# A new order on all engines from the second norm to the second FFN, GpSimd held back at norms, and ten of sixteen low halves moved to it

## The chip, the cores and the metric

The kernel runs as one program on all 8 NeuronCores of one Trainium2 chip (two dies of four cores). Each core computes its own 128 tokens of the sequence with all weights; nothing is exchanged. The metric is device time in microseconds of the slowest core. A measurement of this kernel can tell a difference of about 2% from none.

## What is computed

A two-layer trunk on 1024 tokens and 16 meta tokens, width 1024, FFN width 2816 (11 groups of 256). Layer 0 is a gated linear recurrence, layer 1 a sliding-window attention with sinks over keys and values shared from layer 0's output:

```python
for layer in range(DEPTH):
    if layer < N_A:
        mix = hgrn2_mixer(h, w_in_a[layer], lb_all[layer], gnorm_a[layer], w_out_a[layer])
    else:
        mix = swa_sink_mixer(h, w_q_b[j], k_sh, v_sh, sinks_b[j], w_out_b[j],
                             bias_meta, bias_band, band_mask)
    h = layer_norm(ALPHA * h + mix, ln_gain[layer, 0], ln_bias[layer, 0])
    h = layer_norm(ALPHA * h + swiglu(h, w_ffn_in[layer], w_ffn_out[layer]),
                   ln_gain[layer, 1], ln_bias[layer, 1])
```

The four layer norms are numbered 0 to 3. "The second norm" is norm 1, behind the first FFN; norm 2 stands between the attention's output projection and the second FFN.

## The kernel before, in words

**Products in two halves.** Every large matrix product is made three times in fp32r: with the high half of the weights (WH) and their low half (WL), and with the high and the low half of the activations (XH, XL, both views of XB). Weights come in units of 128 x 1024 fp32 (512 KB); a unit is named by its matrix, as in.1.0.2 (layer 1, group 0, quarter 2 of the input projection) or out.0.1 here for layer 1's down projection, group 0, half 1. For each unit three things happen in turn: SP loads it into a raw buffer; ACT writes the high half (split_hi, L541); DVE (split_lo, L550) or GpSimd (split_pool, L560) subtracts and writes the low half. A raw buffer may be loaded again when its low half is made, and SP issues loads in one fixed order (stream, L515). Thirteen raw buffers and fourteen WH/WL places are there in the second FFN.

**Order.** Nothing is scheduled at run time. The order on each engine is written out by hand in functions (attn_tensor, attn_scalar, attn_vector, later_gpsimd, ffn_scalar, ffn_vector), and split_points() says at which named point of these functions how many units are split. Engines meet by semaphores; each engine runs its own list strictly in order, so whatever stands behind a waiting instruction waits too. lo_on_gpsimd() says which low halves GpSimd makes.

**A norm.** norm_half adds the product's bank to the residual rows R and takes statistics (L1299, L1302); norm_total; GpSimd raises the variance to -1/2 (norm_gpsimd, L1343); norm_rows applies mean and gain (L1329) and then scale and bias (L1335), each in two halves of 512 columns, all four with operands in SBUF. TensorE transposes R (norm_tensor, L1351), ACT copies the high half into XB (norm_scalar, L1360), DVE the low half (L1372). While TensorE waits for R at norm 2 it runs warm-up matmuls (keep_clock, L710).

**Attention.** For four batches of heads b: scores(b), DVE's logits (L1950, L1956), ACT's exps (L1869), DVE's over_total (the scaling L1965), turn(b) (transposes L1782, L1783), copies of the turned probabilities by ACT and DVE (L1878, L1972), attend(b) (L1799), copies of the result in two halves (attended), and out_b(b, hf), the output projection.

**Second FFN.** 11 steps j, each of 4 input units into a bank, silu on ACT (L1576), the product with the up half on DVE (product_of, L1634), two transposes on TensorE in the middle of the next step, and the two halves of the hidden rows (hidden: ACT L1568, DVE L1626), which the down projection of step j reads while step j+1's input product is done.

Of the kernel before, what the change touches and what calls it, by code (L numbers as in the profile page):

```python
# [20 lines left out]
ACT = mybir.ActivationFunctionType  # L21
# [247 lines left out]

POOL_FIRST = [0, 0, 0, 0, 1, 0, 0, 0, 1, 0, 0, 0, 0, 0, 0, 0, 0, 0, 1, 0, 0, 0, 0, 0, 0]  # L270


def lo_on_gpsimd(u):
# [9 lines left out]
    return n in (1, 2, 6) or n >= 12 and n % 4 == 3  # L283
# [7 lines left out]
def split_points():  # L291
# [63 lines left out]
def trunk(nc, A, out):  # L355
    ctx = ExitStack()
    with ctx:
# [1201 lines left out]
        def ffn_scalar(act, layer, norm):  # L1559
# [41 lines left out]
            else:  # L1601
                norm_scalar(act, norm, 0, ACC[0])
                split_hi(act, ("ob", 1, BATCHES - 1))
                for s, (j, t) in enumerate(steps):
                    if s > 0:
                        hidden(s - 1)
                        split_hi(act, ("turn", layer, j, t))
                    silu(s)
                    split_hi(act, ("in", layer, j, t))
# [9 lines left out]
        def ffn_vector(dve, layer, norm):  # L1619
# [49 lines left out]
            else:  # L1669
                norm_stats(dve, norm, 0)  # L1670
                norm_rows(dve, norm, 0)
                norm_split_vector(dve, norm, 0, ACC[0])
                split_lo(dve, ("norm", 2))
                for s, (j, t) in enumerate(steps):
                    if s > 0:
                        hidden(s - 1)
                        split_lo(dve, ("turn", layer, j, t))
                    product_of(s)
                    if s == 0:
                        split_lo(dve, ("ob", 1, BATCHES - 1))  # L1680
# [37 lines left out]
        def attn_tensor(pe):  # L1718
# [128 lines left out]
        def attn_scalar(act):  # L1847
# [47 lines left out]
            queries_turned(0)  # L1895
            norm_scalar(act, 1, 1, ACC[1])
            split_hi(act, ("queries", 2))
# [45 lines left out]
        def attn_vector(dve):  # L1943
# [37 lines left out]
            norm_stats(dve, 1, 1)  # L1981
            split_lo(dve, ("queries", 0))
            norm_rows(dve, 1, 1)
            split_lo(dve, ("queries", 1))
            split_lo(dve, ("queries", 2))
# [232 lines left out]
```

## Time and profile before

| what | us |
|---|---|
| runs (three) | 769.0, 698.84, 700.27; median 700.27 |
| profiled execution | 702.16 |
| its span, slowest core (5) | 699.3 |
| its span, fastest core (6) | 689.3 |
| TensorE busy | 672.8 (96%) |
| DVE / ACT / GpSimd busy | 461.2 / 355.7 / 171.4 |

A span goes from a core's first to its last instruction; the execution's own time has 2.9 us around the longest span. TensorE is busy nearly always, so the question is at which places it is idle or slow, and what it waits for there; the clock column gives the share of 2.4 GHz that TensorE was granted. One of the three runs, 769.0, was disturbed.

### The profile page before, as it was taken

The numbers are of one execution on the slowest core, as the hardware profiler recorded it, in microseconds if no ns is written. First come the engines' busy times: TensorE is split into PE (matmuls) and PEld (weight loads), VectorE is DVE, ScalarE is ACT, GpSimd is POOL, SyncE is SP. The second block draws the span as 40 slices with busy tenths as digits, with TensorE's granted clock in tenths as the row PEclk, the third lists the DMA queues.
The fourth block names the chain that finished last, engine by engine and source line by source line (L and its number), as shares of the span: only waits on it lengthen the run. The fifth ranks groups of instructions, "written<-read, shape, count | busy, mean of one in ns | idle before, by whom it ended". The sixth has DMA issues, their size and how long they took to land.

```text
span 699.3 us, 10885 instructions; the slowest of 8 cores (689.3 to 699.3 us)
## 1 busy us (share of the span) xinstructions
PE 672.8 (96%) x3416; PEld 547.8 (78%) x3416; DVE 461.2 (66%) x597; ACT 355.7 (51%) x517; POOL 171.4 (25%) x116
## 2 busy tenths in 40 slices
PE   7999999999999999999999999999998888999995
PEld 5687878888787778887677988999977667788884
DVE  4530377773731387767974778776775866988994
ACT  4641376545441466547433566544435674666660
POOL 0046530000245500003104000000028543444340
PEclk9999999999999999999999999999999997888887
DMA  8960379823540331248566996786636877999940
GB/s 254 284 201 31 122 125 149 214 95 121 154 148 30 121 121 61 91 150 257 186 201 175 263 300 214 246 254 212 190 90 174 230 232 208 311 343 330 322 171 30
DMA packets 35735, 129.54 MB, mean 185 GB/s; under 512 B 4080, under 2 KB 4288, under 8 KB 35680
## 3 DMA queue, kind: packets, MB, share of 16 engines
q1 hardware_dynamic: 32256, 116.73, 52.7%
q0 software_dynamic: 3008, 11.62, 9.2%
q10 hardware_dynamic: 416, 0.50, 0.3%
q8 instruction: 29, 0.48, 0.3%
q14 instruction: 26, 0.21, 0.1%
HBM read 124.50 MB, written 4.33 MB: 184 GB/s over the span
## 4 chain that ended last, share of the span: by engine, by line
PE 82%; DVE 7%; issue 4%; ACT 3%; DMA 2%; POOL 1%; DVEq 0%; SPq 0%; ACTq 0%; POOLq 0%
PE bank L579 16%; PE bank L580 15%; PE bank L581 15%; PE bank L1402 8%; PE bank L1505 5%; PE bank L1506 4%; PE bank L1507 4%; PE bank L1403 4%; DVE WL L550 3%; DMA raw<-in_weights 2%; PE bank L656 2%; PE bank L797 2%; ACT WH L541 1%; POOL WL L560 1%; PE bank L801 1%
## 5 line engine op out<-in xcount | busy, mean ns | idle before, releaser
L550 DVE TENSOR_TENSOR WL<-raw,WH 128x1024 fp32r<-128x1024 f32 x136 | 175.5, 1337 | 65.3 <-ACT WH L541 65.0
L541 ACT ACTIVATE WH<-raw 128x1024 fp32r<-128x1024 f32 x157 | 156.4, 1049 | 13.0 <-DMA raw<-in_weights 12.3
L579 PE MATMUL bank<-WH,XB 128*128 128x512 f32 (+1 forms) x264 | 110.6, 419 | 4.6 <-DVE WL L550 4.6
L580 PE MATMUL bank<-WL,XB 128*128 128x512 f32 (+1 forms) x264 | 107.8, 408 | 0.0
L581 PE MATMUL bank<-WH,XB 128*128 128x512 f32 (+1 forms) x264 | 107.7, 408 | 0.0
L579 PE MATMUL bank<-WH,XRH 128*128 128x512 f32 x224 | 90.3, 403 | 0.6 <-DVE WL L550 0.6
L550 DVE TENSOR_TENSOR XRL<-raw,XRH 128x1024 fp32r<-128x1024 f32 x28 | 35.8, 1285 | 80.8 <-ACT XRH L541 80.8
L580 PE MATMUL bank<-WL,XRH 128*128 128x512 f32 x224 | 88.8, 397 | 0.0
L581 PE MATMUL bank<-WH,XRL 128*128 128x512 f32 x224 | 88.8, 396 | 0.0
L1402 PE MATMUL bank<-XB,WH 128*128 128x416 f32 x288 | 87.3, 368 | 0.0
L1403 PE MATMUL bank<-XB,WL 128*128 128x208 f32 x288 | 74.3, 258 | 0.0
L560 POOL TENSOR_TENSOR WL<-raw,WH 128x1024 fp32r<-128x1024 f32 x21 | 55.8, 2666 | 59.7 <-ACT WH L541 59.6
L579 PEld LDWEIGHTS bank<-WH,XB 128*128 128x128 f32 (+1 forms) x264 | 49.4, 187 | 20.7 <-issue 7.4
L581 PEld LDWEIGHTS bank<-WH,XB 128*128 128x128 f32 (+1 forms) x264 | 49.3, 187 | 15.0
L580 PEld LDWEIGHTS bank<-WL,XB 128*128 128x128 f32 (+1 forms) x264 | 49.4, 187 | 13.5
L1403 PEld LDWEIGHTS bank<-XB,WL 128*128 128x128 f32 x288 | 55.0, 191 | 0.4
L1505 PE MATMUL bank<-WH,HWH 128*128 128x512 f32 (+1 forms) x132 | 54.5, 413 | 0.8 <-DVE HWL L1626 0.8
L1402 PEld LDWEIGHTS bank<-XB,WH 128*128 128x128 f32 x288 | 54.1, 188 | 1.2
L1506 PE MATMUL bank<-WL,HWH 128*128 128x512 f32 (+1 forms) x132 | 53.8, 407 | 0.0
L1507 PE MATMUL bank<-WH,HWL 128*128 128x512 f32 (+1 forms) x132 | 53.7, 407 | 0.0
L579 PEld LDWEIGHTS bank<-WH,XRH 128*128 128x128 f32 x224 | 42.2, 189 | 11.3 <-issue 1.8
L581 PEld LDWEIGHTS bank<-WH,XRL 128*128 128x128 f32 x224 | 42.2, 188 | 10.2
(225 smaller groups left out, 1079.3 us busy)
## 6 DMA issues: line engine op xcount, KB each, us to landing
raw<-in_weights SPq DMA_DIRECT2D x157, 512.0 KB, 6.2
raw<-in_hist SPq DMA_DIRECT2D x28, 512.0 KB, 4.7
bias_raw<-in_weights SPq DMA_DIRECT2D x15, 512.0 KB, 14.6
out_raw<-in_weights SPq DMA_DIRECT2D x8, 512.0 KB, 15.2
bias_scratch<-AO POOLq DMA_DIRECT2D x1, 3712.0 KB, 41.2
R<-in_weights SPq DMA_DIRECT2D x6, 512.0 KB, 13.5
side_raw<-in_weights SPq DMA_DIRECT2D x6, 512.0 KB, 13.7
gainB<-in_ln_gain POOLq DMA_DIRECT2D x4, 512.0 KB, 5.9
```

The source lines that it names most:

```text
L541: nc.scalar.activation(hi, raw_of(u), ACT.Copy).then_inc(hi_done, 1)
L550: nc.vector.tensor_tensor(lo, raw_of(u), hi.bitcast(F32), ALU.subtract)\
L560: nc.gpsimd.tensor_tensor(lo, raw_of(u), hi.bitcast(F32), ALU.subtract)\
L579: nc.tensor.matmul(to, sh, wh, start=one, stop=False)
L580: nc.tensor.matmul(to, sh, wl, start=False, stop=False)
L581: m = nc.tensor.matmul(to, sl, wh, start=False, stop=end)
L656: m = nc.tensor.matmul(bank[2][:, cols], FH[:, c, cols], VH[k % 2][:, cols], start=k == 0 and a == 0, stop=k == HIST - 1 and a == GROUP - ...
L1402: nc.tensor.matmul(bank[m][:, 0:2 * BOTH], WH[at][:, cols], XB[:, k, :], start=k == 0, stop=False)
L1403: return nc.tensor.matmul(bank[m][:, 0:BOTH], WL[at][:, cols], XB[:, k, 0:BOTH], start=False, stop=k == KT - 1)
L1505: nc.tensor.matmul(to, sh, wh, start=j == 0 and k == 0, stop=False)
L1506: nc.tensor.matmul(to, sh, wl, start=False, stop=False)
L1507: m = nc.tensor.matmul(to, sl, wh, start=False, stop=j == FG - 1 and k == 1)
```

## The change

From norm 1 on, the hand-written lists of TensorE, ACT, DVE and GpSimd are reordered, and a few splits move:

- lo_on_gpsimd: of the second FFN's first sixteen units GpSimd makes ten low halves (0.0, 0.1, 0.2, 1.0, 1.2, 1.3, out.0.1, 2.1, 2.2, out.1.1), before four (0.1, 0.2, 1.2, out.1.1). From the seventeenth on nothing changes.
- split_points: one unit more before norm 2 (batch 3), one fewer at norm 2.
- rows_ready: GpSimd waits, at norms, until DVE has written both halves of R before it makes more low halves or loads gain and bias.
- attention: scores(3) before attend(1), out_b(1,0) before turn(2), out_b(1,1) before attend(2); on ACT and DVE some copies, splits and the load of the activation table change places.
- second FFN, first steps: ACT makes the high halves of a step before silu, DVE makes the hidden rows' low half before some of the weights' low halves.

```diff
+POOL_SECOND = [1, 1, 1, 0, 1, 0, 1, 1, 0, 1, 0, 1, 1, 0, 0, 1]
...
-    return n in (1, 2, 6) or n >= 12 and n % 4 == 3
+    return POOL_SECOND[n] > 0 if n < len(POOL_SECOND) else n % 4 == 3
...
-        points.append((("batch", b), DONE[("values", 1)], [2, 0, 2, 1][b]))
+        points.append((("batch", b), DONE[("values", 1)], [2, 0, 2, 2][b]))
...
-    points.append((("norm", 2), DONE[("ob", 1, BATCHES - 2)], 6))
+    points.append((("norm", 2), DONE[("ob", 1, BATCHES - 2)], 5))
...
+                split_hi(act, ("in", 1, 0, 0))
+                silu(0)
+                hidden(0)
+                split_hi(act, ("turn", 1, 1, 0))
+                split_hi(act, ("in", 1, 1, 0))
+                silu(1)
+                hidden(1)
...
                 split_lo(dve, ("norm", 2))
...
+                product_of(0)
+                split_lo(dve, ("ob", 1, BATCHES - 1))
+                hidden(0)
+                split_lo(dve, ("in", 1, 0, 0))
+                split_lo(dve, ("turn", 1, 1, 0))
+                product_of(1)
+                split_lo(dve, ("in", 1, 1, 0))
+                hidden(1)
+                product_of(2)
...
             scores(2)
+            scores(3)
             attend(1)
-            scores(3)
             out_b(0, 0)
             out_b(0, 1)
+            out_b(1, 0)
             turn(2)
-            out_b(1, 0)
+            out_b(1, 1)
             attend(2)
             turn(3)
-            out_b(1, 1)
             attend(3)
...
+            norm_scalar(act, 1, 1, ACC[1])
+            split_hi(act, ("queries", 2))
             m.then_inc(a_snk, 1)
+            split_hi(act, ("qb", 1, 0))
             values_of(0)
+            queries_turned(0)
             keys(0)
-            split_hi(act, ("qb", 1, 0))
...
+            turned(3)
             attended(2)
-            turned(3)
+            nc.scalar.activation(set_row[0:1, 2:3], tiny[0:1, 0:1], ACT.Silu)
             attended(3)
-            nc.scalar.activation(set_row[0:1, 2:3], tiny[0:1, 0:1], ACT.Silu)
...
-            norm_split_vector(dve, 1, 1, ACC[1])
...
             nc.vector.tensor_scalar(QK[:, 512:1024], bank[1][:, :], HD ** -0.5, None, ALU.mult).then_inc(a_q, 1)
+            over_total(0)
...
+            def rows_ready(pool, i, t):
+
+                pool.wait_ge(n_y[i][t], 2)
+
+            def rows_second():
+                rows_used(2)
+                rows(3)
...
             norm_gpsimd(pool, 2, 0)
+            split_pool(pool, ("ob", 1, 0))
+            rows_ready(pool, 2, 0)
...
             split_pool(pool, ("norm", 2))
+            rows_second()
             split_pool(pool, ("ob", 1, BATCHES - 1))
```

**GpSimd from the end of attention into the second FFN.** Before (WH0 is ob.1.3, stat the norm's power, WH4 and WH5 in.1.0.1 and in.1.0.2):

```order
L560 TENSOR_TENSOR WL0<-raw4,WH0 128x1024
L1343 TENSOR_TENSOR stat<-stat,minus_half 128x1
L560 TENSOR_TENSOR WL4<-raw0,WH4 128x1024
L560 TENSOR_TENSOR WL5<-raw1,WH5 128x1024
L560 TENSOR_TENSOR WL2<-bias_raw,WH2 128x1024
L2018 DMA gainB<-in_ln_gain 128x1024
L2018 DMA biasB<-in_ln_bias 128x1024
L560 TENSOR_TENSOR WL4<-bias_raw,WH4 128x1024
L560 TENSOR_TENSOR WL9<-bias_raw,WH9 128x1024
```

Now (WH1 is in.1.0.0, WH8 in.1.1.0, WH10 in.1.1.3, WH6 out.0.1, WH11 in.1.2.1, WH12 in.1.2.2):

```order
L561 TENSOR_TENSOR WL1<-raw5,WH1 128x1024
L561 TENSOR_TENSOR WL4<-raw0,WH4 128x1024
L1344 TENSOR_TENSOR stat<-stat,minus_half 128x1
L561 TENSOR_TENSOR WL5<-raw1,WH5 128x1024
L561 TENSOR_TENSOR WL8<-bias_raw,WH8 128x1024
L561 TENSOR_TENSOR WL2<-bias_raw,WH2 128x1024
L2039 DMA gainB<-in_ln_gain 128x1024
L2039 DMA biasB<-in_ln_bias 128x1024
L561 TENSOR_TENSOR WL10<-raw3,WH10 128x1024
L561 TENSOR_TENSOR WL6<-side_raw,WH6 128x1024
L561 TENSOR_TENSOR WL11<-raw5,WH11 128x1024
L561 TENSOR_TENSOR WL12<-raw0,WH12 128x1024
```

Two low halves stand ahead of the norm's power (the first was DVE's), and four that were DVE's stand behind the gain and bias loads; between the power and WL5 lies the new wait, which is no row.

**DVE at the head of the second FFN.** Before (HB is the product with silu, HWL0 the hidden rows' low half):

```order
L1634 TENSOR_TENSOR HB0<-bank0,G2 128x256
L550 TENSOR_TENSOR WL10<-raw3,WH10 128x1024
L550 TENSOR_TENSOR WL3<-R1,WH3 128x1024
L550 TENSOR_TENSOR WL6<-side_raw,WH6 128x1024
L550 TENSOR_TENSOR WL0<-raw4,WH0 128x1024
L550 TENSOR_TENSOR WL11<-raw5,WH11 128x1024
L1626 TENSOR_TENSOR HWL0<-bank2,HWH0 128x2x128
L550 TENSOR_TENSOR WL12<-raw0,WH12 128x1024
L550 TENSOR_TENSOR WL13<-raw1,WH13 128x1024
L550 TENSOR_TENSOR WL1<-raw2,WH1 128x1024
L1634 TENSOR_TENSOR HB1<-bank1,G2 128x256
```

Now:

```order
L1644 TENSOR_TENSOR HB0<-bank0,G2 128x256
L551 TENSOR_TENSOR WL3<-R1,WH3 128x1024
L1636 TENSOR_TENSOR HWL0<-bank2,HWH0 128x2x128
L551 TENSOR_TENSOR WL0<-raw4,WH0 128x1024
L551 TENSOR_TENSOR WL13<-raw1,WH13 128x1024
L551 TENSOR_TENSOR WL1<-raw2,WH1 128x1024
L1644 TENSOR_TENSOR HB1<-bank1,G2 128x256
```

Four low halves left this stretch, and the hidden rows' low half stands behind one weight's low half instead of five.

**TensorE in attention, after the first attend.** Before:

```order
L1799 MATMUL bank<-G,VV 64x256 x2
L1769 MATMUL bank<-KA,QA 128x208 x4
L1799 MATMUL bank<-QK,VV 64x256 x4
L1769 MATMUL bank<-KA,QA 128x208 x4
L579 MATMUL bank<-WH,YH 128x512
```

Now:

```order
L1820 MATMUL bank<-G,VV 64x256 x2
L1790 MATMUL bank<-KA,QA 128x208 x8
L1820 MATMUL bank<-QK,VV 64x256 x4
L580 MATMUL bank<-WH,YH 128x512
L581 MATMUL bank<-WL,YH 128x512
```

Both remaining score products (KA, QA) stand ahead of attend(1) (QK, VV), with the output projection right behind it.

## Rows read from the trace of the kernel before

**Rows 1.** The list of cores: span and mean granted clock.

```profile
core 2: 699.2 us, clock 0.965
...
core 5: 699.3 us, clock 0.963
core 6: 689.3 us, clock 0.996
```

**Rows 2.** TensorE's waits, core 5, 480 to 700 us: total, times, longest.

```profile
PE bank L1351 <- DVE R L1335: 4.3, 4, 3.0
PE bank L1782 <- DVE QK L1993: 0.9, 1, 0.9
PE bank L1505 <- DVE HWL L1626: 0.8, 1, 0.8
PE bank L1782 <- DVE PR L1965: 0.8, 1, 0.8
PE bank L1754 <- POOL WL L560: 0.7, 1, 0.7
```

**Rows 3.** Timeline of TensorE, core 5, around norm 2: start, duration, instruction.

```profile
571.38 3.62 PE L710 MATMUL bank<-const 128*128 128x256 f32 x16
...
582.12 0.99 PE L579 MATMUL bank<-WH,XB 128*128 128x512 f32 x1
...
586.04 0.39 PE L579 MATMUL bank<-WH,XB 128*128 128x512 f32 x1
...
586.74 0.39 PE L579 MATMUL bank<-WH,XB 128*128 128x512 f32 x1
...
588.21 0.43 PE L579 MATMUL bank<-WH,XB 128*128 128x512 f32 x1
...
589.00 0.43 PE L579 MATMUL bank<-WH,XB 128*128 128x512 f32 x1
```

**Rows 4.** The same timeline in core 2.

```profile
573.50 3.62 PE L710 MATMUL bank<-const 128*128 128x256 f32 x16
...
583.58 0.58 PE L579 MATMUL bank<-WH,XB 128*128 128x512 f32 x1
```

**Rows 5.** Timeline of DVE, core 5.

```profile
513.78 1.42 DVE L1335 SCALAR_TENSOR_TENSOR R<-R,stat,biasB 128x512 f32<-128x512 f32 x2
...
544.00 3.09 DVE L1965 TENSOR_SCALAR PR<-PR,sm 128x208 f32<-128x208 f32 x4
...
547.89 1.04 DVE L1965 TENSOR_SCALAR PR<-PR,sm 128x208 f32<-128x208 f32 x4
...
575.02 5.57 DVE L1335 SCALAR_TENSOR_TENSOR R<-R,stat,biasB 128x512 f32<-128x512 f32 x2
580.52 0.68 DVE L1372 TENSOR_TENSOR XB<-bank,XB 128x512 fp32r<-128x512 f32 x1
...
584.36 2.35 DVE L550 TENSOR_TENSOR WL<-bias_raw,WH 128x1024 fp32r<-128x1024 f32 x2
...
600.62 4.20 DVE L550 TENSOR_TENSOR WL<-out_raw,WH 128x1024 fp32r<-128x1024 f32 x2
```

**Rows 6.** Timeline of GpSimd (POOL), core 5.

```profile
539.15 7.12 POOL L560 TENSOR_TENSOR WL<-raw,WH 128x1024 fp32r<-128x1024 f32 x3 [1.90 <-ACT WH L541]
...
574.83 5.22 POOL L560 TENSOR_TENSOR WL<-raw,WH 128x1024 fp32r<-128x1024 f32 x2
...
582.76 0.60 POOL L2018 DMA_DIRECT2D gainB<-in_ln_gain  x1
...
598.10 4.51 POOL L560 TENSOR_TENSOR WL<-bias_raw,WH 128x1024 fp32r<-128x1024 f32 x1 [14.22 <-ACT WH L541]
```

**Rows 7.** Stretches of core 5: busy (count) by engine, clock, DMA share, GB/s.

```profile
584.00:586.00 2.00, 2.00 (x6) 1.58 (x6) 2.00 (x3) 0.41 (x1) 0.00 (x0) 0.57 0.83 219
...
600.00:625.00 25.00, 25.00 (x100) 20.69 (x99) 22.30 (x18) 14.27 (x20) 10.77 (x4) 0.81 0.99 326
```

**Rows 8.** The same for core 2 around norm 2.

```profile
576.00:586.00 10.00, 5.75 (x30) 4.44 (x29) 9.03 (x7) 3.54 (x5) 10.00 (x6) 1.00 0.36 107
```

More of the change, by code:

```diff
@@ L1603, in ffn_scalar @@
                 split_hi(act, ("ob", 1, BATCHES - 1))
[L1604 to L1607, printed above, removed]
+                split_hi(act, ("in", 1, 0, 0))
[5 more added lines that the diff above has]
+                hidden(1)
+                split_hi(act, ("turn", 1, 2, 0))
+                silu(2)
+                split_hi(act, ("in", 1, 2, 0))
+                for s, (j, t) in enumerate(steps[3:], 3):
+                    hidden(s - 1)
+                    split_hi(act, ("turn", layer, j, t))
                     silu(s)
@@ L1669, in ffn_vector @@
             else:
-                norm_stats(dve, norm, 0)
-                norm_rows(dve, norm, 0)
-                norm_split_vector(dve, norm, 0, ACC[0])
-                split_lo(dve, ("norm", 2))
[L1674 to L1677, printed above, removed]
+                norm_half(dve, 2, 0, 0)
+                norm_half(dve, 2, 0, 1)
+                norm_total(dve, 2, 0)
+                norm_rows(dve, 2, 0)
+                norm_split_half(dve, 2, 0, ACC[0], 0)
+                norm_split_half(dve, 2, 0, ACC[0], 1)
+                split_lo(dve, ("norm", 2))
+                product_of(0)
[7 more added lines that the diff above has]
+                product_of(2)
+                split_lo(dve, ("turn", 1, 2, 0))
+                split_lo(dve, ("in", 1, 2, 0))
+                for s, (j, t) in enumerate(steps[3:], 3):
+                    hidden(s - 1)
+                    split_lo(dve, ("turn", layer, j, t))
                     product_of(s)
-                    if s == 0:
-                        split_lo(dve, ("ob", 1, BATCHES - 1))
                     split_lo(dve, ("in", layer, j, t))
@@ L2001, in attn_vector @@
             over_total(2)
+            split_lo(dve, ("batch", 2))
             turned(2)
             over_total(3)
-            split_lo(dve, ("batch", 2))
             turned(3)
-            attended(2)
-            attended(3)
             split_lo(dve, ("batch", 3))
             split_lo(dve, ("ob", 1, 0))
+            attended(2)
             split_lo(dve, ("ob", 1, 1))
             split_lo(dve, ("ob", 1, 2))
+            attended(3)
         def later_gpsimd(pool):
@@ L2045, in ffn_splits @@
                     rows(1)
-                for s, (j, t) in enumerate(STEPS[1]) if layer == 1 else []:
-                    if s > 0:
-                        split_pool(pool, ("turn", layer, j, t))
-                    if s == 1:
-                        rows_used(2)
-                        rows(3)
-                    split_pool(pool, ("in", layer, j, t))
                 if layer == 0:
@@ L2058, in ffn_splits @@
                             norm_gpsimd(pool, 1, 0)
+                            rows_ready(pool, 1, 0)
                         split_pool(pool, ("wide", j))
@@ L2071, in later_gpsimd @@
             norm_gpsimd(pool, 0, 1)
+            rows_ready(pool, 0, 1)
             for n in range(8):
@@ L2079, in later_gpsimd @@
             rows_used(1)
+            split_pool(pool, ("queries", 2))
+            split_pool(pool, ("qb", 1, 0))
+            rows_ready(pool, 1, 1)
             rows(2)
-            for point in [("queries", 2), ("qb", 1, 0)]:
-                split_pool(pool, point)
-            for b in range(BATCHES):
-                split_pool(pool, ("batch", b))
-            for b in range(BATCHES - 1):
-                split_pool(pool, ("ob", 1, b))
+            split_pool(pool, ("batch", 0))
+            split_pool(pool, ("batch", 1))
+            split_pool(pool, ("batch", 2))
+            split_pool(pool, ("batch", 3))
             norm_gpsimd(pool, 2, 0)
+            split_pool(pool, ("ob", 1, 0))
+            rows_ready(pool, 2, 0)
+            split_pool(pool, ("ob", 1, 1))
+            split_pool(pool, ("ob", 1, 2))
             split_pool(pool, ("norm", 2))
+            rows_second()
             split_pool(pool, ("ob", 1, BATCHES - 1))
-            ffn_splits(1)
+            split_pool(pool, ("in", 1, 0, 0))
+            split_pool(pool, ("turn", 1, 1, 0))
+            split_pool(pool, ("in", 1, 1, 0))
+            split_pool(pool, ("turn", 1, 2, 0))
+            split_pool(pool, ("in", 1, 2, 0))
+            for j in range(3, FG):
+                split_pool(pool, ("turn", 1, j, 0))
+                split_pool(pool, ("in", 1, j, 0))
             norm_gpsimd(pool, 3, 0)
```

9 lines of the change are left out of this document (3 added, 6 removed).

## The prediction

> **What bounds the kernel now.** I read the list of cores first, then TensorE's waits, and last the timelines of four engines around one norm. The cores differ: core 5 took 699.3 us, core 2 took 699.2, core 6 with a clock of 0.996 took 689.3 [rows 1]. The time is that of the slowest core, so the reader should ask what cores 2 and 5 lose.
>
> TensorE's waits after 480 us are few [rows 2]: 4.3 us in all in front of transposes of the residual rows R, 3.0 of it in one, and single waits of 0.7 to 0.9 us. In the whole second FFN there is one wait, 0.8 us before the first product with the down projection. Matmuls there are back to back, at a granted clock of 0.81 of 2.4 GHz [rows 7]: three take 0.79 us (588.21 to 589.00) where they took 0.70 us at full clock (586.04 to 586.74) [rows 3]. So this stretch is TensorE's, and no reordering elsewhere makes it shorter; what can be won is ahead of it and at its head. Here lies the largest piece: the warm-up matmuls begin at 571.38 and the FFN's first product at 582.12, 10.7 us later, for 8 short transposes [rows 3].
>
> Why this takes so long is in the rows of DVE and GpSimd. The last step of a norm, two SCALAR_TENSOR_TENSOR of L1335, takes 1.42 us at 513.78, where GpSimd is idle, and 5.57 us at 575.02 [rows 5], where GpSimd runs two low halves from 574.83 on (5.22 us) [rows 6]. It is the same with the scaling of a softmax: L1965 takes 3.09 us at 544.00 beside GpSimd's three low halves (539.15 to 546.27) and 1.04 us at 547.89 without [rows 5, 6]. And it holds the other way round: a low half on GpSimd takes about 2.4 us, but 4.51 us at 598.10 while DVE makes its own (L550), and the two L550 at 600.62 then take 4.20 us where two at 584.36 took 2.35 [rows 5, 6]. So operations that read two inputs from SBUF, or scale SBUF rows, exclude GpSimd's and are excluded by them; those that read a bank (L1372, 0.68 us at 580.52 beside GpSimd) are not.
>
> **The change, part by part.** I count from W, the start of the warm-up matmuls (571.38 in core 5).
>
> (1) *Attention.* Low half kv.3, for which TensorE waits 0.7 us at the values [rows 2], no longer meets a DVE low half, as that now stands behind the two low halves of the norm: 0.7 us gained. ACT makes the high halves of three ob units before the values instead of after the keys; GpSimd follows from about 535 and ends near 542.5, before the softmax scaling at 544. That one falls from 3.09 to 1.04 us, and the copy of the second query half (0.7 us) moves ahead of it. The first transposes of the probabilities lose their wait of 0.9 us [rows 2]. Then scores(3) moves before attend(1), and out_b(1,0) before turn(2): work of 1.4 us (six matmuls at 0.23) fills the wait of 0.8 us for PR [rows 2]. Against that, out_b(1,1) no longer stands between turn(3) and attend(3), where TensorE must now wait for the copies of the probabilities out of their banks, about 0.7 us (as L1372's 0.68 [rows 5]) and the signals around it: 0.8 to 1.1 us, of which I take 0.8. Sum: -0.7 -0.9 -0.8 +0.8 = -1.6 us. Bounds: -2.4 (nothing new is waited for) and +0.7 (a low half of GpSimd, 2.3 us, gets in between the four L1965 ahead of turn(3)).
>
> The activation table load, 1.3 us on ACT, now stands before the last attended copy; that copy is wanted only after two out_b of 1.4 us each, so it costs nothing while attend(3) ends 2.8 us before it is wanted, and at most 1 us if not. The DMAs of gain and bias for norm 2 now go out behind three low halves, near 543; norm 2 wants them at W+2.3, near 572. Free.
>
> (2) *The second attention-layer norm.* rows_ready keeps GpSimd waiting until R is written. Queued behind this wait on GpSimd are the low halves in.1.0.2, 1.0, 1.2, then the gain and bias DMAs, then 1.3. The two L1335 take 1.42 us instead of 5.57, so R is ready at W+4.4 and W+5.1 instead of W+6.4 and W+9.2 (575.02 and 5.57 more). The warm-up still ends at W+3.6. First transposes at W+4.5, 0.5 long; a copy to the high half and one to the low half of 0.7 us each, as L1372 [rows 5]; 0.2 us at each of three hand-overs, my estimate; so the product can start at about W+6.9, instead of W+10.7 in core 5 [rows 3] and W+10.1 in core 2 [rows 4]. Gain: 3.2 us in core 2, 3.8 in core 5. Bounds: 1.3 us (the part of the 4.3 us of waits beyond the one of 3.0, if the copies queue) and 4.1, the whole excess of L1335.
>
> The granted clock of core 5 is 0.57 at 584 to 586, after 3.0 us without work; core 2, as long between warm-up and product, kept 1.00 [rows 3, 4, 7, 8]. With 0.9 us of idle time I expect no fall in any core. In core 5 the first nine matmuls of the product ran from 582.12 to 586.04, 1.3 us for each three against 0.70 [rows 3]: 1.8 us more to gain there, nothing in core 2. As core 2 was as slow, this does not move the slowest core. The Trainium skill (TensorE: Matmul & The Clock Gate, Part 1) says that idle time brings the array to 1.2 GHz; core 2's row shows that it need not.
>
> (3) *The head of the second FFN.* Ten of sixteen low halves go to GpSimd, four before. Two of them (in.1.0.0, 0.1) are made before the norm, while DVE and GpSimd have room. The other eight lie in a stretch where DVE makes its own. Since the two exclude each other, I lay them out in one row, with 2.3 us for GpSimd's and 1.13 for DVE's (2.35 for two [rows 5]), alternating: 0.2* to W+7.5, 0.3 to 8.6, 1.0* to 10.9, 1.1 to 12.0, 1.2* to 14.3; two DMA issues of 0.6 us each on GpSimd [rows 6], meanwhile DVE's out.0.0; 1.3* to 17.8; 2.0 to 18.9; out.0.1* to 21.2; 2.3 to 22.3; 2.1* to 24.7; o1.0 to 25.8; 2.2* to 28.1; 3.0 to 29.2; out.1.1* to 31.5; 3.1 to 32.6; and only then DVE's hidden(1). TensorE wants, at 1.39 us a unit and 1.58 once the clock is 0.81: 1.2 at W+16.0, 1.3 at 17.5 (wait 0.3), out.0.1 at 19.4 (wait 1.8), 2.2 at 27.9 (0.2), out(1) with hidden(1) at 31.3 (1.7). Sum 4.0 us of new waits, against the 0.8 us that goes [rows 2]: +3.2 us. Bounds: -0.8 (GpSimd always wins its turn and nothing is late) and +7.2 (six halves moved, each holding DVE off for 2.4 instead of 1.2 us, all of it on the path; 6 x 1.2). I take the laid-out sum, as both kinds of stall stand in the rows. SP's queue gains here: a raw buffer is free when its low half is made, that of in.1.0.1 at W+1 instead of W+6, so the loads run about 4 us ahead and give no wait. From step 3 on the assignment and order are those of before, and TensorE had no wait there in core 5.
>
> On the order of turns I weigh a rule. At 598.10 GpSimd was passed over by DVE for two low halves before its turn came (4.51 us) [rows 6]. The Trainium skill (SBUF — State Buffer, Who interferes with whom) says that whoever issues first holds the shared ports for the whole instruction and the other "fully blocks"; by it GpSimd would get the next turn, as in my layout. By the row, each passing adds 1.13 us to GpSimd's next half, and out.0.1 would come at 22.3: 2.9 us of wait in place of 1.8.
>
> **Sum.** Core 2: -1.6 -3.2 +3.2 = -1.6 us, from 699.2 to 697.6. Core 5: -1.6 -3.8 -1.8 +3.2 = -4.0, to 695.3. The slowest falls from 699.3 to 697.6: -1.7 us. The profiled execution took 702.16 us, 2.9 more than its span, and would take 700.5; the median of the runs was 700.27, 1.9 below it, which gives 698.6 us.
>
> **Rivals.** *A, nothing late at the head.* GpSimd finishes each half before TensorE asks. Then (3) gives -0.8 and the slowest core -1.6 -3.2 -0.8 = -5.6: 694.7 us. For it: the halves out.0.1 and 2.1 miss by under 2 us. Against: 28 us of GpSimd and DVE work in 26 us.
> *B, slower: the exclusion is the bound.* Place: low halves out.0.1 and hidden(1). If (3) exceeds 4.8 us, what (1) and (2) bring is used up; at its bound of +7.2 the sum is -1.6 -3.2 +7.2 = +2.4: 702.7 us. For it: DVE passes GpSimd over; DVE is 22.3 us busy of 25 in core 5's steady part [rows 7], so a backlog drains slowly.
> *C, the lower clock comes earlier.* Core 5's clock went to 0.81 between 586.74 and 588.21, about 5 us after the product began [rows 3]. The Trainium skill (TensorE: Matmul & The Clock Gate, Part 1) describes a peak-current limit at 13/16 of the clock for a whole die; the rows show 0.81, but not in core 6, whose mean clock is 0.996 [rows 1]. If the fall follows the work's start and not the hour, 4.8 us of it move from full clock to 0.81, 0.9 us: 699.5 us.
> *D, the change doesn't do what it says*: ACT or DVE queue ahead of rows_ready so that L1335 still meets a low half. in.1.0.1 ends at W+1.1, L1329 starts at W+2.3, so only a late half could. Then (2) gives 1 us and the time is 700.8.
>
> **How the numbers follow.** Forecast 0.4 (own range 697 to 700.3), A 0.25, B 0.15, C 0.12, D 0.08. A measurement of this kernel tells about 2%, 14 us; no case reaches it in either direction. The range goes from below A (one more us if attention brings its bound) to B's bound: 693.5 to 702.5. Same 0.96; 0.02 on either side for something that I haven't seen.
>
> **What would show it.** After: L1335 at norm 2 in 1.4 us and no GpSimd row beside it; 7 us from warm-up to first product; no clock of 0.5 in core 5; L1965 for batch 0 in 1.0 us; a new wait before attend(3) of about 1 us; waits on GpSimd's or DVE's low halves at out(0) and out(1), some 4 us together. I am wrong if out(0) starts without a wait, or if those waits add up to over 5 us.

## The result, and the profile after

The changed kernel takes 705.96 us (median of 6 runs, 703.75 to 710.29); the kernel before takes 700.51 (median of 6, 698.84 at best). The ratio is 1.0078, with a 95% interval of 1.0056 to 1.0101: slower by 5.5 us, where I had predicted 1.7 us faster and a range that ended at 702.5. That is under the 2% that a measurement of this kernel can tell from none, but the interval leaves out equality. The profiled execution took 706.24 us. Medians here and below take in all runs, while ratios and means over cores leave out those, like the one of 769.0 us and two of e10's four, in which the cores of a die had a much lower mean clock than in the rest.

The list of cores after (span and mean granted clock), to be read beside [rows 1]:

```profile
core 2: 698.0 us, clock 0.989
...
core 4: 704.4 us, clock 0.980
core 5: 699.5 us, clock 0.987
core 6: 698.9 us, clock 0.984
```

Core 2 is 1.2 us faster than it was and core 5 the same; core 6, which had kept its clock before, is 9.6 us slower. (Core 2 reached the first query turn, the transposes of the queries behind norm 1, 1.0 us earlier than before, at 527.4 against 528.4 us; from there to TensorE's end it took 163.3 us both times.) The reader should see two things in the second column: no core has the mean of 0.963 to 0.968 that six cores had before, and none has core 6's 0.996 either.

TensorE's waits after 480 us, core 2 (total, times, longest), beside [rows 2]:

```profile
PE bank L1506 <- DVE HWL L1636: 11.4, 5, 8.7
PE bank L1352 <- DVE R L1336: 3.5, 3, 2.3
PE bank L1820 <- DVE QK L1993: 1.1, 1, 1.1
```

One wait of 8.7 us stands ahead of out(0) (L1506). It is there in every core (8.6 or 8.7 us). Whom it waits for is told by the timelines. DVE, core 2, from norm 2 on (start, duration, instruction, count), beside [rows 5]:

```profile
576.09 1.41 DVE L1336 SCALAR_TENSOR_TENSOR R<-R,stat,biasB 128x512 f32<-128x512 f32 x2
...
580.32 3.23 DVE L551 TENSOR_TENSOR WL<-raw,WH 128x1024 fp32r<-128x1024 f32 x1
583.47 3.42 DVE L551 TENSOR_TENSOR WL<-bias_raw,WH 128x1024 fp32r<-128x1024 f32 x1
586.81 0.41 DVE L1644 TENSOR_TENSOR HB<-bank,G 128x256 f32<-128x256 f32 x1
587.14 12.49 DVE L551 TENSOR_TENSOR WL<-R,WH 128x1024 fp32r<-128x1024 f32 x1
599.56 0.41 DVE L1636 TENSOR_TENSOR HWL<-bank,HWH 128x256 fp32r<-128x256 f32 x1
```

GpSimd in the same stretch, beside [rows 6]:

```profile
577.71 2.38 POOL L561 TENSOR_TENSOR WL<-raw,WH 128x1024 fp32r<-128x1024 f32 x1 [1.79 <-DVE R L1336]
580.03 5.77 POOL L561 TENSOR_TENSOR WL<-bias_raw,WH 128x1024 fp32r<-128x1024 f32 x2
585.74 0.60 POOL L2039 DMA_DIRECT2D gainB<-in_ln_gain  x1
586.34 0.53 POOL L2039 DMA_DIRECT2D biasB<-in_ln_bias  x1
586.88 2.41 POOL L561 TENSOR_TENSOR WL<-raw,WH 128x1024 fp32r<-128x1024 f32 x1
589.25 2.41 POOL L561 TENSOR_TENSOR WL<-side_raw,WH 128x1024 fp32r<-128x1024 f32 x1
591.61 4.64 POOL L561 TENSOR_TENSOR WL<-raw,WH 128x1024 fp32r<-128x1024 f32 x2
596.22 2.33 POOL L561 TENSOR_TENSOR WL<-bias_raw,WH 128x1024 fp32r<-128x1024 f32 x1
```

DVE's low half out.1.0.0, some 1.2 us of work, was issued at 587.14 and ended at 599.63, 1.1 us behind the last of five GpSimd low halves that ran from 586.88 to 598.55 without a gap. Behind it on DVE stands the low half of the hidden product (L1636), and for that TensorE waits. All eight cores have such an operation of 12.5 us. Seven us earlier the same two kinds of operation took turns: 3.23 and 3.42 us on DVE, 5.77 for two on GpSimd, one wait of about 1 us each. GpSimd's rows differ in one point: directly ahead of the five stand the two DMA issues of gain and bias.

Stretches of core 2 (busy time and count of TensorE, its weight load, DVE, ACT, GpSimd; then clock, DMA share, GB/s), beside [rows 7, 8]:

```profile
590.00:600.00 10.00, 1.64 (x8) 0.99 (x6) 10.00 (x3) 5.30 (x7) 8.55 (x4) 0.71 0.98 267
600.00:612.00 12.00, 11.67 (x44) 9.39 (x45) 6.46 (x8) 3.73 (x6) 1.31 (x1) 0.82 0.88 296
612.00:640.00 28.00, 26.37 (x116) 20.59 (x115) 27.59 (x21) 19.84 (x26) 12.27 (x5) 1.00 1.00 332
```

TensorE does 1.64 us of work in ten, and its clock falls to half in the wait and for some 4 us behind it (0.71 and 0.82 as means of the stretches). Then it is granted the full clock until TensorE's work ends, in all eight cores, where six had 0.81 before (core 5's in [rows 7]).

A smaller loss stands at norm 1's second tile. DVE and GpSimd there, core 2 after:

```profile
528.02 5.67 DVE L1336 SCALAR_TENSOR_TENSOR R<-R,stat,biasB 80x512 f32<-80x512 f32 x2
```
```profile
527.98 11.30 POOL L561 TENSOR_TENSOR WL<-raw,WH 128x1024 fp32r<-128x1024 f32 x4
```

The pair of L1336 takes 5.67 us, one turn lost for each of the two. Before, the first took 2.9 and the second 0.74 in core 2, and it was the same in core 5:

```profile
526.91 3.57 DVE L1335 SCALAR_TENSOR_TENSOR R<-R,stat,biasB 80x512 f32<-80x512 f32 x2
```

After, TensorE waits 2.3 us for the second, and in six cores its clock falls to half for some 3.4 to 6.8 us there.

### The profile page after: what moved, and what is told of

Its sections match the earlier page's. It is cut to its first block, busy times and chain, and to the rows that moved or that the text cites. A ratio compares the mean times of both kernels' runs of the same rounds, so it can differ in the third digit from the quotient of the medians.

```text
span 704.4 us, 10889 instructions; the slowest of 8 cores (698.0 to 704.4 us)
## 1 busy us (share of the span) xinstructions
PE 667.3 (95%) x3416; PEld 540.6 (77%) x3416; DVE 467.3 (66%) x591; ACT 355.1 (50%) x517; POOL 181.3 (26%) x122
## 4 chain that ended last, share of the span: by engine, by line
PE 80%; DVE 8%; issue 4%; DMA 3%; ACT 3%; DVEq 0%; SPq 0%; ACTq 0%
PE bank L580 15%; PE bank L582 14%; PE bank L581 14%; PE bank L1403 8%; PE bank L1506 5%; PE bank L1507 4%; PE bank L1508 4%; PE bank L1404 4%; DVE WL L551 3%; ACT WH L542 2%; PE bank L657 2%; PE bank L798 2%; DMA out_raw<-in_weights 2%; DMA raw<-in_weights 1%; DMA raw<-in_x 1%
## 5 line engine op out<-in xcount | busy, mean ns | idle before, releaser
L580 PE MATMUL bank<-WH,XB 128*128 128x512 f32 (+1 forms) x264 | 107.4, 407 | 5.2 <-DVE WL L551 5.1
L582 PE MATMUL bank<-WH,XB 128*128 128x512 f32 (+1 forms) x264 | 104.9, 397 | 0.0
L581 PE MATMUL bank<-WL,XB 128*128 128x512 f32 (+1 forms) x264 | 104.6, 396 | 0.0
L551 DVE TENSOR_TENSOR XRL<-raw,XRH 128x1024 fp32r<-128x1024 f32 x28 | 37.3, 1338 | 79.3 <-ACT XRH L542 79.3
L561 POOL TENSOR_TENSOR WL<-raw,WH 128x1024 fp32r<-128x1024 f32 x25 | 63.6, 2558 | 65.1 <-ACT WH L542 63.2
L1506 PE MATMUL bank<-WH,HWH 128*128 128x512 f32 (+1 forms) x132 | 54.1, 410 | 11.5 <-DVE HWL L1636 11.5
L580 PEld LDWEIGHTS bank<-WH,XB 128*128 128x128 f32 (+1 forms) x264 | 47.2, 179 | 21.8 <-issue 8.7
L582 PEld LDWEIGHTS bank<-WH,XB 128*128 128x128 f32 (+1 forms) x264 | 46.9, 178 | 15.1
L581 PEld LDWEIGHTS bank<-WL,XB 128*128 128x128 f32 (+1 forms) x264 | 47.2, 179 | 13.4
## 6 DMA issues: line engine op xcount, KB each, us to landing
out_raw<-in_weights SPq DMA_DIRECT2D x8, 512.0 KB, 10.7
```

What stands on the lines that cost most here:

```text
L551: nc.vector.tensor_tensor(lo, raw_of(u), hi.bitcast(F32), ALU.subtract)\
L561: nc.gpsimd.tensor_tensor(lo, raw_of(u), hi.bitcast(F32), ALU.subtract)\
L580: nc.tensor.matmul(to, sh, wh, start=one, stop=False)
L581: nc.tensor.matmul(to, sh, wl, start=False, stop=False)
L582: m = nc.tensor.matmul(to, sl, wh, start=False, stop=end)
L1506: nc.tensor.matmul(to, sh, wh, start=j == 0 and k == 0, stop=False)
```

## The experiments

All ratios are against the kernel before, run on the same chip. Four chips saw them (e1 to e4, e5 to e8, e9 and e10, e11 and e12), so kernels from different chips are compared by their ratios and by the traces. As the time is that of the slowest of eight cores and some cores run at 0.81, I also give, from the lists of cores, the mean span of the cores whose mean clock was above 0.975 ("full-clock cores"). Before: 692.9 us for these, 697.9 for the others, which are 194 of 224 on the first of these chips; on the others the full-clock cores of before took 691.8 (8 of 56), 692.9 (22 of 88) and 693.9 (54 of 56). After: 699.8 us, all 48 at full clock, on a chip of its own. So full-clock cores of before alone differ by 2.1 us from chip to chip, which is the margin for any such comparison across chips.

**e1: a hold ahead of GpSimd's second of the five.**

```diff
             split_pool(pool, ("ob", 1, BATCHES - 1))
+            pool.wait_ge(lo_done, LO_COUNT[UNIT_NO[("out", 1, 0, 0)]])
             split_pool(pool, ("in", 1, 0, 0))
```

> After, with one wait added: GpSimd starts its low halves of in(1) of the second FFN only when VectorE has made the low half of out.1.0.0. Theory S (five GpSimd low halves issued back to back keep VectorE's operation out): that low half on VectorE falls from 12.5 us to under 3.5, TensorE's wait ahead of out(0) from 8.7 us to under 2.5, and the time from the first product of this FFN to TensorE's end from 111.5 us to 104 to 108; the median lies 3 to 7 us under the changed kernel's. If the lower clock of 0.81 returns once the gap is gone, that time stays at 107 to 108 (as before) and the gain at 3 to 4. Rival: GpSimd's work comes too late by the 3 us of the hold, and the wait moves to in(1) or out(1) in full: the sum of waits stays at about 9 us, and the median within 1 us of the changed kernel's.

Measured: 701.16 us, ratio 0.9981 (0.9959 to 1.0003). The hold stands in fact behind the first of the five (in.1.1.3). Core 2's row for out.1.0.0:

```profile
588.71 3.24 DVE L551 TENSOR_TENSOR WL<-R,WH 128x1024 fp32r<-128x1024 f32 x1
```

The waits for the hidden product's low half fall from 11.4 to 1.7 us in core 2 (2.6 us for HB and 1.5 for a low half of GpSimd's are new), the stretch from the first product to TensorE's end from 111.3 to 105.0. Full-clock cores: 692.9 us. The waits at the head, of all three kinds, fall from 11.4 to 5.8 us: the stall is the loss, as theory S had it and the rival had not; the four GpSimd low halves behind the hold ran back to back and in turns with DVE's, which speaks against theory S.

**e2: the DMA issues behind the run.**

```diff
             split_pool(pool, ("norm", 2))
-            rows_second()
             split_pool(pool, ("ob", 1, BATCHES - 1))
             ...
             split_pool(pool, ("in", 1, 1, 0))
+            rows_second()
```

> After, with GpSimd's DMA issues of the next gain and bias rows moved from just ahead of the five low halves to just behind them. Rival L (those DMA issues, which ended 0.01 us ahead of the first of the five, are what keeps VectorE out): VectorE's out.1.0.0 takes 3.5 us at most, the wait at out(0) is under 2.5 us, the median 3 to 7 us under the changed kernel's. Theory S (back-to-back low halves do it): VectorE's operation still takes 9 us or more, the wait at out(0) is 7 to 9 us, and the median is within 1 us of the changed kernel's.

Measured: 701.95 us, ratio 0.9981 (0.9960 to 1.0003). DVE's rows in core 2:

```profile
586.13 3.08 DVE L551 TENSOR_TENSOR WL<-R,WH 128x1024 fp32r<-128x1024 f32 x1
589.13 0.41 DVE L1636 TENSOR_TENSOR HWL<-bank,HWH 128x256 fp32r<-128x256 f32 x1
589.47 9.76 DVE L551 TENSOR_TENSOR WL<-raw,WH 128x1024 fp32r<-128x1024 f32 x3
```

Theory S falls: the five low halves follow each other as before, without a gap, and no operation of DVE takes over 3.43 us. The longest wait ahead of out(0) is 2.0. Only the place of two DMA issues of 0.6 and 0.5 us was changed. Full-clock cores: 693.2 us, 6.6 below the changed kernel's.

**e3: five low halves on GpSimd, not ten** (the ones in the table POOL_SECOND at 0, 1, 2, 6 and 15 alone).

> After, but five of the first sixteen low halves of the second FFN on GpSimd and not ten (0.0, 0.1, 0.2, 1.2 and out.1.1 of the first third); the order on all engines stays. Theory S: no run of five is left, so no VectorE low half there takes over 4 us and no wait of TensorE ahead of out(0) passes 3 us; but VectorE has some 5 low halves of 0.6 to 1.2 us more to make, so up to 3 us of small waits stand at in(1) to out(1). Sum: median 2 to 6 us under the changed kernel's. Rival (VectorE's own work is the bound of the head, whoever makes the halves): the wait moves but keeps 6 us or more, median within 1 us of the changed kernel's.

Measured: 700.51 us, ratio 0.9976 (0.9958 to 0.9993); no DVE low half in the second FFN of cores 2 and 5 over 3.43 us. In core 2 the waits for the hidden product's low half are gone from the list, and one of 1.0 us on HB is left. No run stands behind the DMA issues here, and the stall is gone, which agrees with both theories. Full-clock cores take 691.5 us and the others 696.0, which is 1.7 and 2.4 us less than in e2 on the same chip.

**e4: the hold at norm 2 alone, in the kernel before.**

```diff
             norm_gpsimd(pool, 2, 0)
+            pool.wait_ge(n_y[2][0], 2)
```

> The kernel before, with one edit of the change alone: GpSimd waits at norm 2 until both of VectorE's normalised halves are written, ahead of its low halves. My step 2: the pair of L1335 falls from 5.6 to 1.4 us and the stretch from warm-up to first product from 10.1 to 10.7 us to 7 to 8; the median is 2 to 4 us under that of before, if nothing later takes it back. Rival: GpSimd's low halves of in(0) then come 3 us later and the head of the FFN waits for them, within 1 us of before. Rival 2: with the product stretch started without the gap, the lower clock of 0.81 sets in as before or earlier, and takes nothing or up to 1 us.

Measured: 699.65 us, ratio 0.9947 (0.9924 to 0.9970): 3.7 us by the ratio, with an interval of 2.1 to 5.3; step 2 of the prediction had 3.2 in core 2 and 3.8 in core 5. The row:

```profile
578.53 1.41 DVE L1335 SCALAR_TENSOR_TENSOR R<-R,stat,biasB 128x512 f32<-128x512 f32 x2
```

Warm-up to first product is 7.0 us in core 2. But the way of the gain is not the one that I had in mind. Full-clock cores take 692.4 us, 0.5 less than before, and the others 696.6, 1.3 less; what moved is how many there are: 14 of 72 have the lower clock, where 194 of 224 had. The stretch from the first product to the end grew in the full-clock cores of the profiled run to 103.6 to 108.6 us, from 100.8 and 103.3 in cores 6 and 7 before, and in cores 0 and 1, at 0.81 both times, to 110.0 from 108.1. So most of what norm 2 gives is lost again behind it. In core 2 of this kernel 58.9% of the chain that ended last, from 575 us on, is transfers of weights into raw.

**e5 and e6: the DMA issues one step earlier, and within the run.** Each has one of the two added lines; the remarks behind them are mine.

```diff
             rows_ready(pool, 2, 0)
             ...
+            rows_second()                      # e5
             split_pool(pool, ("norm", 2))
-            rows_second()
             split_pool(pool, ("ob", 1, BATCHES - 1))
             split_pool(pool, ("in", 1, 0, 0))
+            rows_second()                      # e6
```

> After, with GpSimd's two DMA issues of the next gain and bias rows one step earlier: right behind the wait of norm 2, so that the run of low halves behind them is eight long and begins at in.1.0.2. Theory L (a run of GpSimd low halves that starts directly behind a DMA issue keeps VectorE's low halves out until the run pauses): VectorE's first low half behind norm 2 (in.1.0.3), which took 3.2 us, takes over 12 us, and TensorE waits over 8 us in in(0) or in(1); out.1.0.0 is no longer the long one. Rival (it is the place in the program, say the unit out.1.0.0 or the buffers there, and not the DMA issue): out.1.0.0 takes 12.5 us again and in.1.0.3 stays at 3.2.

> After, with the same two DMA issues inside the run of five, behind its third low half (in.1.2.1), so that two low halves follow directly. Theory L: VectorE and GpSimd take turns until the issues (3.4 us for each low half on either), and then one VectorE low half is held through the two that follow: 4.5 to 6 us, none over 7. Rival (place or phase alone): 12.5 us as in the changed kernel, or no low half of VectorE over 3.5 us at all.

Measured: 711.38 us (before 703.15) and 705.96 us, one run each. DVE and GpSimd in e5, core 2:

```profile
580.60 13.98 DVE L551 TENSOR_TENSOR WL<-raw,WH 128x1024 fp32r<-128x1024 f32 x1
```
```profile
578.99 0.53 POOL L2039 DMA_DIRECT2D biasB<-in_ln_bias  x1
579.54 2.42 POOL L561 TENSOR_TENSOR WL<-raw,WH 128x1024 fp32r<-128x1024 f32 x1
...
591.17 2.33 POOL L561 TENSOR_TENSOR WL<-raw,WH 128x1024 fp32r<-128x1024 f32 x1
```

In e6, DVE (two operations in the row: one of 3.42 us and then one of 5.84, issued at 597.98) and GpSimd:

```profile
594.64 9.18 DVE L551 TENSOR_TENSOR WL<-raw,WH 128x1024 fp32r<-128x1024 f32 x2
```
```profile
597.51 0.53 POOL L2039 DMA_DIRECT2D biasB<-in_ln_bias  x1
598.05 2.39 POOL L561 TENSOR_TENSOR WL<-raw,WH 128x1024 fp32r<-128x1024 f32 x1
600.39 2.34 POOL L561 TENSOR_TENSOR WL<-bias_raw,WH 128x1024 fp32r<-128x1024 f32 x1
```

Both are as theory L had it. The long operation goes where the DMA issues go, to another unit and another buffer, and it lasts as long as the run behind them: six low halves 13.98 us, five 12.49, two 5.84 (in e5 I had expected eight in a row, but GpSimd came to a pause behind the sixth). All eight cores show it, each within 0.02 us of these figures. In e6 DVE's operation was even issued 0.07 us ahead of the first of the two low halves that it waited for, while GpSimd was at its DMA issue. In e5 TensorE waits 10.7 us at one place of in(0) or in(1).

**e7: also a hold at norm 1.** e2, and:

```diff
             norm_gpsimd(pool, 1, 1)
+            rows_ready(pool, 1, 1)
             split_pool(pool, ("queries", 1))
```

> The loads late as in e2, and one more edit: at norm 1's second tile GpSimd waits for both of VectorE's normalised halves ahead of its low halves of the queries stage, where the changed kernel's two took 2.92 and 2.83 us and TensorE waited 2.3. Theory: the two fall to 0.75 us each, the stretch from the first query turn to the values products goes from 6.7 us to 3.7 to 4.2, the clock's fall to 0.5 just behind it is gone, and all that follows up to norm 2 is 3 to 5 us earlier. What the end gets of it depends on the second FFN. Theory T (its transfers of weights set its end wherever the clock is full, since their pace there is the limit): at most 1.5 us of the gain reaches the median, against e2. Rival (TensorE's own work sets the end): 3 to 4.5 us of it reaches the median.

Measured: 697.25 us, ratio 0.9915 (0.9884 to 0.9946). Waits of TensorE, core 2, and the pair at norm 1:

```profile
PE bank L1506 <- DVE HWL L1636: 3.0, 4, 1.5
PE bank L1481 <- DVE HB L1644: 2.3, 1, 2.3
...
PE bank L1775 <- POOL WL L561: 1.0, 1, 1.0
PE bank L1506 <- POOL WL L561: 1.0, 1, 1.0
```
```profile
526.66 1.41 DVE L1336 SCALAR_TENSOR_TENSOR R<-R,stat,biasB 80x512 f32<-80x512 f32 x2
```

First query turn to values is 3.7 us where it was 6.7 (core 2), and no core's clock falls there. Its ratio is 0.66% below e2's, or 4.6 us; full-clock cores take 690.2 us, 1.6 less than before on this chip, where e2's took 0.3 more than before on its own. So some 2 us reach the end in such cores and more in the median, and theory T, by which it could be 1.5 at most, falls in the form that I gave it; but this compares two chips, and the 1.9 us of the full-clock cores lie within what chips differ by.

**e8: both edits, and the table of e3.**

> As e7, and with five of the first sixteen low halves on GpSimd and not ten. Theory T: cores at full clock end where their weight transfers let them, as in e7, within 1.5 us; cores at 0.81 are bound by TensorE and gain what the head gains; the median of all lies within 1.5 us of e7. Rival (GpSimd's larger share slows VectorE through the head, and the head's waits are the loss): 2 to 4 us under e7.

Measured: 695.43 us, ratio 0.9892 (0.9863 to 0.9920). This is below both kernels, the one before by 7.6 us. Full-clock cores take 690.7 us, as in e7 (690.2); 2 of 32 have the lower clock, against 10 of 32 in e7. So beside the two other edits the split of the low halves made the work in such cores no faster, where e3 against e2 had shown 1.7 us; the difference from e7, which is within the intervals, would be one of clock.

**e9: the old order in the second FFN**, with both holds and the new attention order (the three loops over the steps as before, the old rule for GpSimd's share, norm 2's place in the list of splits as before).

> As e7 up to norm 2 (the changed kernel's attention order and both holds, at norm 1 and at norm 2), but the second FFN in the old order on all three engines, with the old split of the low halves and the loads of gain and bias where they were before. Theory: the gain of e7 and e8 against before (5.9 and 7.6 us) comes from what lies ahead of the first product of the second FFN (1.8 us in attention and 3.2 at norm 2) and the new order in the FFN adds nothing: the median is within 1.5 us of e8. Rival: the new order of the FFN's head carries part of the gain: 2 to 3.5 us above e8, with over 3 us of waits on VectorE's halves ahead of out(0).

Measured: 702.47 us, ratio 0.9998 (0.9983 to 1.0013). My expectation failed, but not as the rival had it. A wait that no other kernel has, core 2:

```profile
PE bank L580 <- DVE YL L1982: 3.5, 1, 3.5
```

With the old split, in.1.0.0's low half is DVE's and stands ahead of attended(3), which the new attention order has moved behind the splits. Values to warm-up takes 44.4 us in core 2 against 39.6 in e7, with the clock at half for a while, and full-clock cores take 696.5 (before there: 692.9).

**e10: e8 once more.**

> The kernel of e8 once more, word for word, on one chip with e9: its median is 6 to 9 us under the kernel before, as it was, if the result of e8 is to be relied on.

Measured: 696.10 and 697.26 us, 5.5 to 6.7 under the 702.8 of the kernel before. That agrees with e8 at its lower end; there is no interval.

**e11: e9 with the new split ahead of norm 2** (in.1.0.0 on GpSimd, the changed kernel's places of the splits; the FFN in the old order).

> As e9 (the second FFN in the old order on all engines), but with in.1.0.0's low half on GpSimd and the places of the splits ahead of norm 2 as in the changed kernel, so that VectorE writes attended(3)'s tile without that low half ahead of it. Theory: e9 lost its gain in that one place (TensorE waited 3.5 us for that tile, and the stretch from values to warm-up went from 39.6 to 44.9 us); here the stretch is 39.6 again, and since the order of the FFN itself is worth little, the median is 695 to 698.5 us. Rival: the old order of the FFN costs as such: the stretch from the first product to TensorE's end is 3 us or more longer than e8's 106, and the median 699 to 702.

Measured: 695.56 us, ratio 0.9935 (0.9914 to 0.9956), on a chip where the kernel before took 700.78 and 54 of its 56 cores had the full clock. Values to warm-up is 39.6 us, and full-clock cores take 690.4, as in e7 and e8, and 3.5 less than before there. So the new order within the second FFN is worth nothing that can be measured in full-clock cores; what pays lies ahead of it. For cores at 0.81 it is not shown, as only 2 of e11's 48 had that clock. And the gain of 0.65% is there without any change of clock.

**e12: a pause behind the DMA issues.** The changed kernel, and one line:

```diff
             rows_second()
+            pool.wait_ge(f_hid[1], 1)
             split_pool(pool, ("ob", 1, BATCHES - 1))
```

> The changed kernel, with GpSimd waiting directly behind its two DMA issues until VectorE has written the first hidden product, which comes some 0.3 us later; then the five low halves follow back to back as in the changed kernel. If what keeps VectorE out is a run that starts without any pause behind a DMA issue: no low half of VectorE takes over 3.5 us, the wait at out(0) is under 3 us, and the time 698 to 703. If a DMA issue acts on the whole run behind it, pause or not: one low half of VectorE takes 9 us or more again.

Measured: 700.56 us, one run (before 700.78). GpSimd and DVE, core 2:

```profile
589.33 0.53 POOL L2039 DMA_DIRECT2D biasB<-in_ln_bias  x1
590.41 3.18 POOL L561 TENSOR_TENSOR WL<-raw,WH 128x1024 fp32r<-128x1024 f32 x1 [0.56 <-DVE HB L1644]
593.56 3.34 POOL L561 TENSOR_TENSOR WL<-side_raw,WH 128x1024 fp32r<-128x1024 f32 x1
```
```profile
590.12 1.21 DVE L551 TENSOR_TENSOR WL<-R,WH 128x1024 fp32r<-128x1024 f32 x1
...
592.78 8.53 DVE L551 TENSOR_TENSOR WL<-raw,WH 128x1024 fp32r<-128x1024 f32 x3
```

With a pause of 0.56 us every low half of the run waits one turn, none more. So a DMA issue does not act on the run behind it whatever stands between. But two things changed at once: DVE's low half was issued within the pause (590.12), in all eight cores, and went ahead of the run. Whether the pause does it, or that DVE comes first, no run separates.

## Why the prediction was wrong

*What bounds the kernel*: half right. The time sat at the head of the second FFN and at the norms, and at 0.81 TensorE was busy nearly throughout it. But time won at norm 2 alone did not come through to the end in cores of either clock (e4). That a core with the full clock is bound otherwise, by halves and by transfers, stood in core 6's span and I drew nothing from it.

*Step 1, attention*: its own part was right, and it lacked a part. With the norm mended (e7), first query turn to warm-up takes 43.3 us in core 2 against 45.1 before: 1.8 less, predicted 1.6. The new wait ahead of attend(3) is 1.1 us (0.8 to 1.1 was said), and L1986 for batch 0 takes 1.04 us. But in the changed kernel the 0.7 us that I expected to gain at the values turned into 2.1 lost (6.7 us from first query turn to values, 4.6 before). I had seen that kv.3 no longer meets a DVE low half, and not asked what GpSimd's run meets instead: both halves of the norm's last step, which before took one lost turn between them and now take two. Why DVE's second half went ahead of GpSimd's next low half before, and does not now, I can't tell. In the six cores where the clock falls behind that wait, another 1.3 to 2.5 us go (39.7 to 40.8 from values to warm-up against 38.3 and 38.4 in cores 2 and 1). Step 1 came to -0.1 us in core 2 and to between +1.5 and +2.6 in cores with the fall.

*Step 2, norm 2*: right at its place. The pair takes 1.41 us, warm-up to first product 6.91 us in every core (6.9 was said), in core 2:

```profile
572.45 3.62 PE L711 MATMUL bank<-const 128*128 128x256 f32 x16
...
579.36 0.47 PE L580 MATMUL bank<-WH,XB 128*128 128x512 f32 x1
```

The clock of 0.5 in core 5 is gone at this place. What was wrong is that the sum carries the 3.2 us to the end in full: in e4, which has this edit alone, they make 0.5 us in full-clock cores and 1.3 in the others, and the rest of the median's 3.7 us goes with fewer cores at 0.81, for a reason that no run shows.

*Step 3, the head of the second FFN*: this is the step that failed, and with it the sign. I had laid the low halves out "alternating", as two engines that take turns. In e1, e2, e3, e7, e8 and e12 they do, at 3.4 us for a half on either. In the changed kernel five halves of GpSimd went ahead of one of DVE, because the run starts directly behind two DMA issues: I had those in my row of operations as 1.2 us of time and nothing else. The wait at out(0) alone is 8.7 us where I had 4.0 for all of them (11.4 in core 2 for all waits on the hidden product's low half), and the prediction said that it would be wrong if they passed 5. Rival B had the place and the kind of loss, and nearly its size (7.2), but not the cause.

The sum hides this in core 2. First product to TensorE's end takes 111.3 us, 3.2 more than before, which is my +3.2 to the tenth and is an accident: 8.7 us of wait and the half clock behind it, less what the full clock gives back where there had been 0.81. Six cores had this refund. Cores 6 and 7 had had the full clock already: there the same stretch grew by 10.3 and 8.6 us, and all from the first query turn on by 8.2 and 7.4. In e5, where all eight cores come to 0.81 in the head of the second FFN, as six had before, and the stall stands at another place of that head, the stretch is 118.6 us in core 2, 10.5 more than before. The stall's own price is best read from full-clock cores: 6.6 to 6.9 us (699.8 against 693.2 in e2 and 692.9 in e1, on another chip, so give or take what chips differ by). The 2.1 us lost at norm 1, and what the clock's fall there takes, are in e1 and e2 too and come on top.

The rest of the distance is that the slowest core counts. Which core is late at the first query turn varies from run to run before any changed code (525.5 to 528.4 us before, 525.8 to 532.0 after, 524.7 to 526.7 in e8). I had built the sum on cores 2 and 5 as they started in one run; in the changed kernel all eight cores have the same loss, so the one that starts last ends last. And the profiled run of before was 1.9 us above its median, which I did allow for.

*The rule on turns.* I had weighed a rule of the Trainium skill (SBUF — State Buffer, Who interferes with whom), "Whoever issues first gets the shared pair for the whole instruction", from which I took turns, against one row in which DVE had passed GpSimd over. The runs have turns and passing over: DVE's operation, pending from 587.14, was not next at 589.29, nor at three more ends of GpSimd's instructions, and in e6 it was issued first and still went last. The measurement decides: the pending engine does not always get the ports at an instruction's end.

*Rivals.* A (nothing late) did not come, though e3 came near it in core 2. C did not: no core of the changed kernel has 0.81 at all (its price of 0.9 us was small by 0.2, as 4.8 us of work at full clock take 5.9 at 0.81). (Where it comes, it takes pairs of cores and not a whole die, as shown below.) D did not. B gave 702.7 us, and the range ended at 702.5, so that it did not hold even this rival.

Open: what in the hardware makes the run keep the ports; why fewer cores have 0.81 in e4, e7 and e8 than in the kernel before on the same chips; why a start 5 us earlier at the second FFN is worth only 1.1 to 3.5 us to full-clock cores (e8, e7, e11); whether the pause of e12 or DVE's being first restores the turns; why both halves lose a turn at norm 1 after and one did before; and how much of e8's advantage over e7 is more than chance. The attention order was not run by itself.

## What to carry to other kernels

Where two engines share a port, a queue's order is not only a matter of time: look at what stands directly ahead of a run of port-holding operations, and don't place a DMA issue of GpSimd's directly ahead of one while another engine has work there; behind the run (e2), or with a wait of 0.56 us between in which DVE's operation came first (e12), the stall was gone. Hold the engine that fills time at every step on which all others wait: the two holds at norms gave 0.5% (e4) and 0.7% (e7 against e2, on two chips), and the order within the FFN gave nothing in full-clock cores. When a few cores of the profile run at another clock than the rest, work the sum out for both, since the number of cores of each kind can change with an edit, as in e4, and carry most of the gain.

## What the runs showed of the hardware

- A low half on DVE (128x1024, two inputs from SBUF) needs 1.21 us and was kept pending for 12.49, 13.98 and 5.84 us by five, six and two GpSimd operations of the same form that began 0.01 to 0.02 us behind a DMA issue on GpSimd. Behind a pause of 0.56 us in which DVE's was issued, or with no DMA issue ahead, the two engines took turns (3.1 to 3.5 us each).
- The clock of 0.81 comes to the cores in pairs, 0 and 1, 2 and 3, 4 and 5, 6 and 7: in e7 only cores 6 and 7 had it (0.967 and 0.968 as means), in e4 only 0 and 1 (0.965 and 0.968). In all 123 runs that the means over cores are taken from, the two cores of a pair stood on the same side of 0.975. In e7's core 6 the stretch from 605 to 625 us:

```profile
605.00:625.00 20.00, 20.00 (x80) 16.61 (x79) 17.83 (x14) 12.50 (x16) 7.16 (x3) 0.81 1.01 323
```

- This cost a core some 5 us of its span (697.9 against 692.9 us before, 695.2 against 690.2 in e7).
- A wait of 2.3 us of TensorE's at norm 1 was followed by the half clock in six cores and not in cores 1 and 2 (after); one of 8.7 us was in all eight.
